# Attention branch with shared keys: weights turned undivided, output rows scaled later

## What was changed

For B nothing is divided any more before the turn. `minima` and `exps` put B's minima and sums of all eight jobs into a table `late` (minima and sums for 8 heads and 8 jobs of 128 positions). `turn_probs` waits in B for the exponentials, as in A; `divide` is left for M alone. When all of B's exponentials are done, DVE subtracts the sinks (`late_gaps`, end of step 37), ACT takes one exponential of 64 columns (start of step 38), DVE adds and takes the reciprocals (`late_factors`, step 38, slice 2), TensorE turns the 128x64 table (`turn_late`, slice 4, into the bank of part b, which M does not use), DVE copies it (`late_copy`, slice 6), SP stores it to `late_dram` and loads it back in four pairs of 64-partition rows (`load_late`, behind the first gate's load), and DVE multiplies B's output rows in place (`late_use`, 8 times 128x512, slices 2 and 6 of steps 40 to 43).

```
-DIVIDE_BEHIND = {"A": 0, "B": 2, "M": 3}
+DIVIDE_BEHIND = 3
...
+        LATE_AT = [(merge_from + d, k) for d in (10, 11, 12, 13) for k in (2, 6)]
+        late_from = last_job_of[5] + LAG
...
+            if KIND[j] == "B":
+                head = 2 * v + u + 4 * e
+                return late[:, 0, t, head:head + 1], late[:, 1, t, head:head + 1]
...
+            def load_late(q):
+
+                sp.wait_ge(factor_used, 2 * (6 + q - 1))
+                for e in range(2):
+                    head = late_dram[8 * (q + 4 * e):8 * (q + 4 * e) + 8, :].rearrange("t p -> (t p)")
+                    sp.dma_start(factor_rows[64 * e:64 * e + 64, q % 2, :], head.partition_broadcast(64)
+                                 ).then_inc(factor_in[q % 2], 16)
...
             sp.dma_start(first_gate, w_gate[0].rearrange("(k p) n -> p k n", p=P)[:, :, 0:P]).then_inc(first_gate_in, 16)
+            sp.wait_ge(late_copied, 1)
+            sp.dma_start(late_dram, late_rows).then_inc(factors_out, 16)
+            sp.wait_ge(factors_out, 32)
+            for q in range(4):
+                load_late(q)
...
-                if kind == "B":
-                    act.wait_ge(sink_gap, count_b(n) + 1)
-                    act.activation(small[:, n % 2, 8:12], small[:, n % 2, 8:12], ACT.Exp).then_inc(sink_exp, 1)
...
+                if j == late_from + 1:
+                    act.wait_ge(shift_ready, 2)
+                    act.activation(late[:, 0], late[:, 0], ACT.Exp).then_inc(shift_exp, 1)
...
-                if kind == "B":
-                    dve.wait_ge(min_done, 2 * n + 2)
-                    sinks = neg_sink[:].rearrange("p (e u) -> p u e", e=2)[:, 2 * v:2 * v + 2, :]
-                    dve.tensor_tensor(small[:, n % 2, 8:12].rearrange("p (u e) -> p u e", u=2),
-                                      small[:, n % 2, 0:4].rearrange("p (u e) -> p u e", u=2), sinks,
-                                      ALU.subtract).then_inc(sink_gap, 1)
...
             def divide(n):
-                j, v = PAIRS[n]
-                kind = KIND[j]
                 dve.wait_ge(exp_done, 2 * n + 2)
-                total = small[:, n % 2, 4:8]
-                if kind == "B":
-                    dve.wait_ge(sink_exp, count_b(n) + 1)
-                    link(dve.tensor_tensor(small[:, n % 2, 12:16], total, small[:, n % 2, 8:12], ALU.add))
-                    total = small[:, n % 2, 12:16]
-                link(dve.reciprocal(small[:, n % 2, 16:20], total))
...
+                link(dve.reciprocal(small[:, n % 2, 8:12], small[:, n % 2, 4:8]))
...
+            def late_gaps():
+
+                dve.wait_ge(exp_done, 2 * pairs_before(last_job_of[5] + 1))
+                dve.tensor_tensor(late[:, 0], late[:, 0], neg_sink[:].unsqueeze(1).to_broadcast([P, 8, 8]), ALU.subtract
+                                  ).then_inc(shift_ready, 1)
+
+            def late_factors():
+
+                dve.wait_ge(shift_exp, 2)
+                link(dve.tensor_tensor(late[:, 1], late[:, 1], late[:, 0], ALU.add))
+                dve.reciprocal(late[:, 0].rearrange("p h t -> p t h"), late[:, 1]).then_inc(factors_ready, 1)
+
+            def late_copy():
+                dve.wait_ge(late_turned, 1)
+                dve.tensor_copy(late_rows, ps[0:64, PB, 0:P]).then_inc(late_copied, 1)
+
+            def late_use(m):
+
+                q, half = divmod(m, 2)
+                dve.wait_ge(o_done, pairs_before(last_job_of[5] + 1))
+                dve.wait_ge(factor_in[q % 2], 32 * (3 + q // 2 + 1))
+                dst = attn_out[:, 6 + q, half * 512:(half + 1) * 512]
+                dve.tensor_tensor(dst, factor_rows[:, q % 2, half * 512:(half + 1) * 512], dst, ALU.mult).then_inc(factor_used, 1)
...
+                    if (j, k) in LATE_AT:
+                        late_use(LATE_AT.index((j, k)))
+                    if j == late_from + 1 and k == 2:
+                        late_factors()
+                    if j == late_from + 1 and k == 6:
+                        late_copy()
...
-                if KIND[j] == "A":
+                if KIND[j] == "M":
+                    pe.wait_ge(prob_done, 2 * count_m(n) + u + 1)
+                else:
                     pe.wait_ge(exp_done, 2 * n + u + 1)
-                else:
-                    pe.wait_ge(prob_done, 2 * count_bm(n) + u + 1)
...
+            def turn_late():
+
+                pe.wait_ge(factors_ready, 2)
...
+                pe.transpose(ps[0:64, PB, 0:P], late[:, 0].rearrange("p h t -> p (h t)"), ident[:]).then_inc(late_turned, 1)
```

More of the change, by code:

```diff
@@ L244, in layer @@
     factor_dram = nc.dram_tensor("factors", (12, S), F32, kind="Internal").ap()
+    late_dram = nc.dram_tensor("late_factors", (NT * 8, P), F32, kind="Internal").ap()
     with ExitStack() as whole:
@@ L398, in input_projections @@
         head_rstd = sb("head_rstd", [P, 2, 10])
-        small = sb("small", [P, 2, 20])
+        small = sb("small", [P, 2, 12])
         parity = sb("parity", [P, 2])
@@ L410, in input_projections @@
                  (("max", 32), ("e", 96), ("total", 32), ("f", 96))}
+        late = sb("late", [P, 2, 8, 8])
+        late_rows = stats[0:64].rearrange("p g t c -> p (g t c)")[:, 0:P]
         pos_in, const_in = sem("pos_in"), sem("const_in")
@@ L534, in v_wait, with count_m @@
                 eng.wait_ge(pv_done, before)
[L536 to L540, removed]
+        def count_m(n):
+            return sum(KIND[j] == "M" for j, _ in PAIRS[:n])
         def prob_of(n, u):
@@ L1057, in minima @@
                     ins.then_inc(min_done, 1)
-                if kind == "B":
-                    dve.wait_ge(min_done, 2 * n + 2)
-                    sinks = neg_sink[:].rearrange("p (e u) -> p u e", e=2)[:, 2 * v:2 * v + 2, :]
-                    dve.tensor_tensor(small[:, n % 2, 8:12].rearrange("p (u e) -> p u e", u=2),
-                                      small[:, n % 2, 0:4].rearrange("p (u e) -> p u e", u=2), sinks,
-                                      ALU.subtract).then_inc(sink_gap, 1)
             def divide(n):
-                j, v = PAIRS[n]
-                kind = KIND[j]
                 dve.wait_ge(exp_done, 2 * n + 2)
-                total = small[:, n % 2, 4:8]
-                if kind == "B":
-                    dve.wait_ge(sink_exp, count_b(n) + 1)
-                    link(dve.tensor_tensor(small[:, n % 2, 12:16], total, small[:, n % 2, 8:12], ALU.add))
-                    total = small[:, n % 2, 12:16]
-                link(dve.reciprocal(small[:, n % 2, 16:20], total))
-                c0 = 0 if has_prev(j) else P
+                link(dve.reciprocal(small[:, n % 2, 8:12], small[:, n % 2, 4:8]))
                 for u in range(2):
                     for e in range(2):
-                        i = 16 + 2 * u + e
-                        ins = dve.tensor_scalar(prob_of(n, u)[:, e, c0:256], prob_of(n, u)[:, e, c0:256],
-                                                small[:, n % 2, i:i + 1], None, ALU.mult)
+                        i = 8 + 2 * u + e
+                        ins = dve.tensor_scalar(prob_of(n, u)[:, e, :], prob_of(n, u)[:, e, :], small[:, n % 2, i:i + 1],
+                                                None, ALU.mult)
                         if e == 0:
@@ L1194, in _ @@
                         merge_use(MERGE_AT.index((j, k)))
+                    if (j, k) in LATE_AT:
[4 more added lines that the diff above has]
+                        late_copy()
                     for step in step_slices(j):
                         kind = KIND[j - LAG] if j - LAG < NJ else None
-                        if kind in ("B", "M") and k == step + DIVIDE_BEHIND[kind]:
+                        if kind == "M" and k == step + DIVIDE_BEHIND:
                             at(divide, steps_before(j) + step_slices(j).index(step))
@@ L1217, in _ @@
                     merge_factors()
+                if j == late_from:
+                    late_gaps()
         @block.tensor
@@ L1354, in turn_probs @@
                 ins.then_inc(prob_turned, 1)
+            def turn_late():
+                pe.wait_ge(factors_ready, 2)
+                pe.wait_ge(sq_done, count(QK_KINDS, last_job_of[5] + 1))
+                pe.wait_ge(normed, count(QK_KINDS, last_job_of[5] + 1))
+                pe.wait_ge(v_done, count(V_KINDS, last_job_of[5] + 1))
+                pe.transpose(ps[0:64, PB, 0:P], late[:, 0].rearrange("p h t -> p (h t)"), ident[:]).then_inc(late_turned, 1)
             def weigh_values(n):
@@ L1416, in _ @@
                             at(turn_probs, steps_before(j) + second_turns(j)[k] - 1, 1)
+                        if j == late_from + 1 and k == 4:
+                            turn_late()
                         if 0 <= j - 1 < NJ and k in turn_at(j - 1)[0:BATCHES[KIND[j - 1]]]:
```

9 lines of the change are left out of this document (5 added, 4 removed).

## What the kernel has to compute

```
def banded_attn(q, k, v, max_dist, sink=None):
...
    s = jnp.where(mask, s, -jnp.inf)
    lse = jax.nn.logsumexp(s, axis=-1)
    if sink is not None:
        lse = jnp.logaddexp(lse, sink.astype(jnp.float32)[None, :, :, None, None])
    p = jnp.exp(s - lse[..., None])
    o = jnp.einsum('nhgbqk,nhbkd->nhgbqd', p.astype(v.dtype), vw)
```

## Baseline

| | us |
|---|---|
| median of 3 runs (lowest, highest) | 1660.35 (1658.68, 1660.78) |
| the profiled execution's own time | 1662.04 |
| its span | 1660.3 |
| PE busy in the span | 1614.4 |
| DVE, ACT, POOL busy | 1064.9, 707.9, 908.0 |

### One profiled run, no edit

The page is one execution under the profiler, slowest core; times in us unless marked ns, Lnnn a source line. Parts: engine busy times, 40 slices in busy tenths (PEclk is TensorE's granted clock), DMA queues, the critical chain, the costliest instruction groups (busy, mean ns, idle before and its releaser), DMA issues.

```text
span 1660.3 us, 22840 instructions
## 1 busy us (share of the span) xinstructions
PE 1614.4 (97%) x8386; PEld 1329.6 (80%) x8386; DVE 1064.9 (64%) x1576; ACT 707.9 (43%) x1268; POOL 908.0 (55%) x683
## 2 busy tenths in 40 slices
PE   6998999999989999999999999999999999999999
PEld 5887888877868888888888887878888888888887
DVE  7555243357876493222655246988888888889896
ACT  5455465544554443333411233434334334454442
POOL 5642656643322188766344656989999999400000
PEclk9999999999999999999999999999999999999999
DMA  6113011012010143332455810223222222497253
GB/s 225 39 61 106 1 39 42 1 39 59 23 37 26 52 115 101 102 108 99 138 157 161 265 64 32 84 89 92 86 77 76 76 90 83 159 337 254 90 165 137
DMA packets 145146, 165.51 MB, mean 100 GB/s; under 512 B 16708, under 2 KB 97292, under 8 KB 145036
## 3 DMA queue, kind: packets, MB, share of 16 engines
q1 hardware_dynamic: 144604, 164.04, 30.7%
q10 hardware_dynamic: 432, 0.01, 0.0%
HBM read 131.40 MB, written 32.62 MB: 99 GB/s over the span
## 4 chain that ended last, share of the span: by engine, by line
PE 61%; POOL 2%; DVE 1%; ACT 0%; issue 0%; POOLq 0%; ACTq 0%
PE ps L3071 25%; PE ps L3172 13%; PE ps L2151 10%; PE ps L2191 7%; PE ps L2207 5%; POOL f_lo L1878 1%; PE ps L2142 1%; PE ps L2200 0%; POOL ffn_area L1890 0%; POOL ffn_area L1888 0%; POOL ffn_area L1891 0%; POOL ffn_area L1893 0%; DVE t_all L2831 0%; DVE ffn_area L2115 0%; POOL f_lo L2804 0%
## 5 line engine op out<-in xcount | busy, mean ns | idle before, releaser
L2804 POOL TENSOR_TENSOR f_lo<-ffn_area,f_hi 128x1024 fp32r<-128x1024 f32 (+1 forms) x83 | 198.8, 2414 | 20.5 <-ACT f_hi L2677 20.5
L3071 PE MATMUL ps<-t_all,f_hi 128*128 128x512 f32 x528 | 164.1, 392 | 1.9 <-DVE t_all L2831 1.6
L2677 ACT ACTIVATE f_hi<-ffn_area 128x1024 fp32r<-128x1024 f32 x85 | 80.2, 946 | 174.2 <-PE ps L3071 162.8
L3172 PE MATMUL ps<-attn_lo 128*128 128x512 f32 x624 | 143.7, 389 | 0.0
L3172 PEld LDWEIGHTS ps<-attn_lo 128*128 128x128 f32 x624 | 117.2, 188 | 24.4
L3071 PE MATMUL ps<-act_hi,f_hi 128*128 128x512 f32 x336 | 132.8, 395 | 1.3 <-POOL f_lo L2804 1.3
L1878 POOL TENSOR_TENSOR f_lo<-ffn_area,f_hi 128x1024 fp32r<-128x1024 f32 (+1 forms) x42 | 98.0, 2337 | 63.7 <-ACT f_hi L1722 63.7
L3071 PE MATMUL ps<-act_hi,f_lo 128*128 128x512 f32 x336 | 131.8, 392 | 0.0
L691 POOL TENSOR_SCALAR head_rstd<-head_ss 128x8 f32<-128x8 f32 (+2 forms) x42 | 11.0, 261 | 220.0 <-DVE head_ss L982 220.0
L3071 PE MATMUL ps<-act_lo,f_hi 128*128 128x512 f32 x336 | 130.8, 389 | 0.0
L1280 PE MATMUL ps<-w_hi,act_hi 128*128 128x512 f32 (+1 forms) x320 | 122.8, 384 | 5.7 <-DVE w_lo L507 2.6
(11 more groups left out here) (358 smaller groups left out, 4427.2 us busy)
## 6 DMA issues: line engine op xcount, KB each, us to landing
ffn_area<-in_w_up_dram SPq DMA_DIRECT2D x44, 512.0 KB, 5.2
gate<-gates SPq DMA_DIRECT2D x24, 512.0 KB, 3.7
ffn_area<-in_w_gate_dram SPq DMA_DIRECT2D x23, 512.0 KB, 5.1
z<-attn_out SPq DMA_DIRECT2D x22, 512.0 KB, 2.6
gates<-ffn_area SPq DMA_DIRECT2D x40, 256.0 KB, 2.1
t_raw<-in_w_down_dram SPq DMA_DIRECT2D x34, 256.0 KB, 6.7
attn_out<-in_x_dram SPq DMA_DIRECT2D x16, 512.0 KB, 5.9
f_raw<-in_w_down_dram SPq DMA_DIRECT2D x26, 256.0 KB, 4.5
```

Of the source, the lines that this page charges most:

```text
L2677: act.activation(part_place(p, part, f_hi, first_hi), part_source(p, part), ACT.Copy).then_inc(w_hi_done, 1)
L2804: pool.tensor_tensor(part_place(p, part, f_lo, first_lo), part_source(p, part), part_place(p, part, f_hi, first_hi).bitcast(F32), ALU.subt ...
L3071: ins = pe.matmul(out, w, a, start=(start and k == 0 and i == 0), stop=(stop and k == 3 and i == 2))
L3172: ins = pe.matmul(down_bank(i, t), z[a][:, t * P:(t + 1) * P], w[b], start=(k == 0 and n == 0), stop=(k == DEPTH - 1 and n == 2))
```

## A guess before measuring

TensorE, busy 97% of the span, was taken as the bound; 9.1 + 4.7 + 1.0 - 0.9 - 0.6 = 13.3 us off the profiled 1662.04 gave 1648.7, or a median of 1647.0 us (1643.5 to 1653.5).

## Timing with the edit

| | before | changed |
|---|---|---|
| median of 6 runs, us (lowest, highest) | 1659.59 (1658.29, 1662.48) | 1648.41 (1644.15, 1649.47) |
| profiled execution, us (span) | 1662.04 (1660.3) | 1648.01 (1646.1) |

The account below looks back on a forecast made before the run.

Parts of the forecast that it names:

- Term (1): Steps 30 to 37: all eight waits of TensorE's turns of B's blocks for the quotient go, 9.1 us gained.
- Term (2): Slow-clock stretches behind the two longest waits, in steps 31 and 36, go with them: 1.6 and 3.1, together 4.7 us.
- Term (3): Smaller waits queued behind the removed work (normalisation 0.3, key copy 0.6, L1303 0.1) shorten: 1.0 us gained.
- New waits, -0.9 us: Step 36 loses 0.8 us to a late block copy or rotated queries, the larger counting; step 31 loses 0.1.
- Step 38, -0.6 us: The added transpose on TensorE costs 0.3 us, and its wait for the sums' reciprocals another 0.3.
- Late multiplications and rows, 0: Steps 40 to 43: eight multiplications fit VectorE's idle time and their rows land in time, cost 0.
- the signs named beforehand: No turn waits for DVE; clock 1.00 in steps 31, 36; ordinary steps 15.6 us, step 36 near 14; memory steps 10.4.
- ACT as the next bound of every step: Rival: TensorE meets block copies and rotation every step, losing 0.5 us in each of 7; gain 9.8, 1650.5 us; chance 0.08.
- Slower through late rows: Rival: late factor rows hold DVE and TensorE in steps 40 to 43; at 20 us landing, 1669 us; chance 0.03.
- Nothing moves: Rival: the gap only shifts, a later stage being paced by something else, as POOL in the feed-forward; 1660 us; chance 0.03.
- The clock that goes its own way: Rival: the clock stays low without the long waits, so only idle time returns; gain 8.6, 1651.7 us; chance 0.12.

Follow-up runs that it names:

- the unwaited quotient: Changed kernel with VectorE again computing branch B's sums, reciprocals and multiplications into a tile nothing reads, TensorE not waiting for them: 1650.28 us.
- the run with three waits of steps 32 to 34: Changed kernel with the quotients of the first pairs of steps 32, 33 and 34 back and waited for, multiplying by 1.0: 1647.42 us.
- the run with three long waits: Changed kernel with waited-for quotients in the first pairs of steps 32, 33 and 34, each lengthened by nine more small reciprocals: 1655.62 us.
- the mended version: Changed kernel with step 36's last two casts later, step 35's normalisation between the minima's halves, step 31's behind both, ahead of the output's copy: 1641.67 us.
- the run with one wait: Changed kernel with one quotient, that of step 36's first pair, back and waited for by TensorE's turn, multiplying by 1.0: 1649.75 us.

## Looking back

### Why the prediction was right, and where its sizes were off

**Term (1), 9.1 us of waits:** right, all eight went, for the reason given: the unwaited quotient leaves steps 32 to 34 at 15.4 us. One row was misread without harm: the exponential at 414.69 in the earlier trace rows is the second half's first, and the first half's ended at 414.39, which leaves more room. Too small by the overlap that a wait breaks: the steps whose wait stood alone, 30 and 32 to 34, gained 0.88 to 1.00 for waits of 0.66 to 0.78, some 0.2 more each. A ninth wait, 0.24 us in step 39, lay behind the window of the earlier trace rows: it was for a quotient of M, which stood behind a merge in DVE's queue. It went too, and that step gained 0.40.

**Term (2), 4.7 us of clock:** right for the profiled pair, in which both stretches went, but its reason was too strong. Over all profiles here, ten waits of 1.6 us or more stood in steps 31 to 36: behind six the clock was at the lower level (1.95, 2.65, 2.24, 1.79, 1.80, 2.25), behind four it was not (1.90, 1.92, 1.62, 2.26); behind none up to 1.33 us there. A wait that the change does not touch, for POOL's rotation in step 29, stands in all twelve profiles, 1.88 to 2.12 us long: three times the clock fell behind it (before, the changed kernel, the run with three waits of steps 32 to 34), nine times it did not. That makes nine falls in 22 waits. A pair of them, in the changed kernel and in the run with three long waits (the first two rows are of the former):

```profile
344.37 0.66 PE L1342 MATMUL ps<-ident,qk 128*128 128x128 f32 x4 [1.93 <-POOL qk L736]
...
344.37:348.00 3.63, 3.63 (x17) 3.34 (x18) 0.67 (x2) 1.40 (x4) 0.00 (x0) 0.58 0.00 0
```

```profile
345.48 0.66 PE L1361 MATMUL ps<-ident,qk 128*128 128x128 f32 x4 [1.90 <-POOL qk L738]
...
345.48:348.00 2.52, 2.52 (x18) 2.35 (x19) 0.42 (x1) 1.14 (x3) 0.00 (x0) 1.00 0.03 7
```

The three executions that fell in step 29, and no others, also fell behind a wait of 0.94 to 0.96 us at 156 to 158 us (the second of the earlier trace rows), a wait that all twelve have: there the execution, and not the length of the wait, tells the falls apart. So a removed long wait gives back its clock loss only in the executions that had one. The timed runs point the same way: 27 of the kernel before had mean clocks from 0.993 (1661.8 and 1663.7 us) to 0.998 (1656.0 to 1658.1), on average 0.9957; six of the changed kernel 0.996 to 1.000, on average 0.9977. The difference, 0.0019 before rounding, is 3.2 us in 1650 in place of 4.7; with six runs against 27, and clocks given to 0.001, it is uncertain by more than 2 us, so 4.7 is not excluded. The means, 1659.9 and 1647.7, differ by 12.2, which leaves 9.0 for everything else, where the forecast had 13.3 - 4.7 = 8.6. The profiled execution of before, at 0.993, had more than its share of falls, which goes with 14.0 us between the profiles and 11.2 between the medians. The Trainium skill (TensorE: Matmul & The Clock Gate, "Part 1: The HAM clock gate") has the monitor running free of the kernel; the pairs above agree with it. No run here shows the monitor itself, and what decides in a given execution stays open.

**Term (3), 1.0 us behind the removed work:** right in sum. Step 35 gained 1.59 for the 1.48 of its terms; its wait for the normalisation went from 0.95 to 0.75, for the 0.17 forecast. The run with the unwaited quotient prices what queues behind it at 3.4 us, more than 1.0; but there TensorE, no longer waiting, reaches those places earlier than it did in the kernel before, and the multiplications are chained. The wait for the normalisation of step 31 did not shorten (1.12 to 1.11): POOL's roots bound it (VectorE stands 0.17 us for them in the changed kernel), not the minima ahead of it, and it went in the mended version, with part of the merge moved out of the way of the sum of squares and the normalisation ahead of the copy.

**New waits, -0.9 us:** mis-sized, and the cause was half right. The copy that the prediction saw was late by 0.71 for its 0.6; the copy before it, late by 0.98, and the copy of the queries, late by 0.37 for the key's turn, it did not count. That is 2.1 us and not 0.8. All three stand on ACT behind casts that wait for a transfer; the rotated queries, counted as the larger of the two, were not waited for. This term is why step 36 gained 3.58 instead of 4.95; moving the two casts gave 1.7 back.

**Step 38, -0.6 us:** the transpose took 0.27 and no wait; the step grew by 0.15. **Late multiplications and rows, 0:** right, 0.1 us in all; rows landed in 3.8 us.

**The sum:** that 13.6 in the traces lies so near to 13.3 is in part luck. Step 36 gained 1.4 less than forecast, the nine other steps together 1.6 more, most of it the 0.2 beside each wait and steps 38 and 39. Of the signs named beforehand, a step 36 near 14 us did not come (15.28); the others did, though the two waits for block copies there, each under 1 us, add to 1.7.

**Rivals.** ACT as the next bound of every step did not come: ordinary steps are busy throughout; it came in step 36 alone (and 0.16 us in step 37). Slower through late rows: not near; the first row was used at 507.11, 14 us after its load's issue at 492.83 (the slack of 9.3 should read 9.5, from 512 to 521.5). Nothing moves: out, though its reading was wrong, since VectorE and not POOL is the busiest engine beside TensorE in the feed-forward (540 us against 380 from 1024 to 1660 us). The clock that goes its own way was half right: it deserved a share of the sum, about 3 us for 4.7 if the timed runs are taken as they stand, more than a chance beside it.

### What to carry to other kernels

A wait of the bounding engine that goes is worth its idle time and a little more (0.2 us each here), and work that it stood for can go where another engine idles. Before counting a long wait's gain, follow the queue of the engine that is waited for next: a cast that waits for a transfer, or a normalisation that waits for POOL, delays everything behind it, and another order may mend it. See also what other engines run beside the instruction that is waited for. Count clock loss behind a wait as a share, not as certain, and read it from several executions.

### What was not expected of the hardware

The clock after equal waits: 2.26 us followed by 1.00 and 2.25 us by 0.66, in two steps of one execution. Its low stretch differed too, 6.31 us before and some 3.4 in the run with one wait. And the quotient itself was slow for a reason that no busy time shows. Its sum of 128x4 on VectorE (L1072 before) takes 0.15 to 0.17 us in 24 of its 42 places in the six runs that have it, and 0.27 to 1.23 us in the other 18. All 18, and none of the 24, begin while POOL's first multiplication by the gains (L702 before) runs, and each ends 0.02 us behind it. In the kernel before, one in step 31, with POOL beside it, and one that stands free:

```profile
381.43 1.80 POOL L702 TENSOR_TENSOR qk<-qk,gains 128x512 f32<-128x512 f32 x2 [1.13 <-DVE qk L1008]
...
381.48 1.23 DVE L1072 TENSOR_TENSOR small<-small 128x4 f32<-128x4 f32 x1
...
390.94 0.16 DVE L1072 TENSOR_TENSOR small<-small 128x4 f32<-128x4 f32 x1 [1.25 <-ACT small L841]
```

POOL's row holds two instructions; the first ends at 382.70 and the sum at 382.72. The quotients that TensorE waited for in steps 30, 31, 33 and 34 had such a sum (0.63 to 1.23 us), and in steps 32 and 36 the first multiplication that began beside the same POOL instruction took 1.07 and 1.17 us in place of 0.35. By these ends VectorE was held until POOL had finished, and a good part of the 9.1 us was that. No run moved POOL's work, so what another order there would have given is not shown.
